# Opening the first two weight units together, by pairs of x's chunks, in a two-block transformer kernel

## The diff under test

Unit 1's weights are issued right after the first pair of x's chunks, ahead of the other three. ScalarE splits unit 1 after the first pair of chunks (before: after the fourth chunk), and VectorE makes its low part, between the second and the third chunk; GpSimd starts with unit 2, once all low parts of x are made. TensorE takes chunks 0 and 1 of unit 0, chunks 0 and 1 of unit 1, chunks 2 and 3 of unit 0, and so on. ScalarE splits unit 2 after two of the eight squares instead of after all. The mean's matmul comes after 12 of the 24 matmuls of the third unit. Two weight splits instead of three stand ahead of the logarithm on ScalarE.

```diff
--- before.py
+++ after.py
@@ -389,6 +389,8 @@
             load(0)
             for c in range(0, NCH, 2):
                 eng.dma_start(x[:, c:c + 2, :], x_t[:, c:c + 2, :]).then_inc(sem(f"x_in{c // 2}"), 16)
+                if c == 0:
+                    load(1)
             kv0 = U0["fox_kv"]
 
             def head_strips(c):
@@ -405,7 +407,7 @@
 
             conv0 = U0["conv"]
 
-            for v in range(1, NU):
+            for v in range(2, NU):
                 if v == U0["qkv0"] + 8:
                     eng.wait_ge(sem("unit_done"), U0["qkv0"])
                     eng.wait_ge(sem("rows_stored"), 16 * 4)
@@ -460,7 +462,22 @@
                 u, q = U0[f"ffn{f}_in"], split_base[f"ffn{f}"]
                 before = x0[(None, "wo0", "sb_o", "fox_o")[f]] if f else 0
 
+                def begin():
+                    first, second = (unit_steps(u + k, bank[k][:, :], a_hi, a_lo, split_base["ffn0_norm"]) for k in range(2))
+                    for c in range(0, NCH, 2):
+                        advance(first, 6)
+                        advance(second, 6)
+                    eng.wait_ge(sem("const_in"), 16)
+                    third = unit_steps(u + 2, bank[2][:, :], a_hi, a_lo)
+                    advance(third, 12)
+                    mean("ffn0")
+                    advance(third)
+                    advance(unit_steps(u + 3, bank[3][:, :], a_hi, a_lo))
+
                 def body(i):
+                    if f == 0 and i == 0:
+                        begin()
+                        return
                     for k in range(4):
                         if i:
 
@@ -469,9 +486,7 @@
                             eng.wait_ge(sem("x_done"), before + 4 + k + 1)
                         unit(u + k, 4 * i, bank[k][:, :], a_hi, a_lo, K8,
                              parts=split_base[f"ffn{f}_norm"] if k == 0 else None).then_inc(sem("unit_done"), 1)
-                        if f == 0 and i == 0 and k == 0:
-                            eng.wait_ge(sem("const_in"), 16)
-                        if k == (1 if f else 2) and i == 0:
+                        if k == 1 and i == 0:
                             mean(f"ffn{f}")
                 groups(eng, f"ffn{f}_in", 4, body, first=1)
                 v, xb = U0[f"ffn{f}_out"], x0[f"ffn{f}_out"]
@@ -1250,19 +1265,20 @@
                         if k % 2 == 0:
                             eng.wait_ge(sem(f"x_in{k // 2}"), 16)
                         act(a_hi[:, k, :], x[:, k, :], ACT.Copy, scale=vcol("ffn0", k)).then_inc(sem("hi_done"), 1)
-                        if k == 3:
+                        if k == 1:
                             split(1)
                     eng.dma_start(con[:, 2 * P:], con_d[:, 2 * P:]).then_inc(sem("const_rest"), 16)
                     for k in range(NCH):
                         if k >= 2:
                             eng.wait_ge(sem("x0_added"), k - 1)
                         act(squares[k % 2][:, :], x[:, k, :], ACT.Square).then_inc(sem("x0_squared"), 1)
-                    split(2)
+                        if k == 1:
+                            split(2)
                     eng.wait_ge(sem("eps_set"), 1)
                     eng.wait_ge(sem("table_stored"), 16)
                 u, q = U0[f"ffn{f}_in"], split_base[f"ffn{f}"]
 
-                early = 2 if f else 3
+                early = 2
 
                 def body(i):
                     if isinstance(i, int) and i == 0:
@@ -1807,6 +1823,10 @@
                     eng.tensor_tensor(w_lo[0][:, 0:K8 * P], raw[0][:, 0:K8 * P], w_hi[0][:, 0:K8 * P].bitcast(F32),
                                       ALU.subtract).then_inc(sem("w_lo_ready"), 1)
                     for k in range(NCH):
+                        if k == 2:
+                            wait("w_hi_ready", 2)
+                            eng.tensor_tensor(w_lo[1][:, 0:K8 * P], raw[1][:, 0:K8 * P], w_hi[1][:, 0:K8 * P].bitcast(F32),
+                                              ALU.subtract).then_inc(sem("w_lo_ready"), 1)
                         wait("hi_done", k + 1)
                         eng.scalar_tensor_tensor(out=a_lo[:, k, :], in0=x[:, k, :], scalar=vcol("ffn0", k),
                                                  in1=a_hi[:, k, :].bitcast(F32), op0=ALU.mult, op1=ALU.subtract)\
@@ -2429,11 +2449,12 @@
                 for v in range(a, min(b, NU)):
                     rest(v)
 
-            eng.wait_ge(sem("w_lo_ready"), 1)
-            rests(1, 2)
+            eng.wait_ge(sem("w_lo_ready"), 2)
+            eng.wait_ge(sem("lo_done"), 2 + NCH)
+            rests(2, 3)
             eng.wait_ge(sem("table_ready"), 2)
             eng.dma_start(table_d[:, :], table[:, :]).then_inc(sem("table_stored"), 16)
-            rests(2, 12)
+            rests(3, 12)
             eng.wait_ge(sem("table_stored"), 16)
             for h in range(0, NH, 4):
                 src = bass.AP(tensor=table_d, offset=h * 1024, ap=[[1024, 4], [0, P], [1, 1024]])
```

## The program it belongs to

```python
def rmsnorm(x, g):
    xf = x.astype(jnp.float32)
    y = xf * lax.rsqrt(jnp.mean(xf * xf, axis=-1, keepdims=True) + EPS)
    return (y * g.astype(jnp.float32)).astype(x.dtype)

def swiglu_ffn(h, w_in, w_out):
    a, b = jnp.split(h @ w_in, 2, axis=-1)
    return (jax.nn.silu(a) * b) @ w_out

x = x + 0.5 * swiglu_ffn(rmsnorm(x, ffn1_norm_g[l]), ffn1_w_in[l], ffn1_w_out[l])
```

## Baseline

| | before |
|---|---|
| time, median of 3 runs | 2896.8 us (2895.25 to 2897.96) |
| the profiled execution's own time / its span | 2897.79 us / 2896.0 us |
| TensorE (PE) busy | 2840.5 us, 98% of the span |
| VectorE / ScalarE / GpSimd busy | 45% / 40% / 39% |
| first product of a weight unit starts at | 9.07 us |
| mean granted clock of TensorE | 0.995 |

### Its profile

How to read it: one execution, slowest core, us unless ns; L and a number is a source line. 1 busy time by engine, 2 the same in 40 slices (tenths; PEclk the granted TensorE clock), 3 DMA queues, 4 the chain that set the end, 5 groups by cost and what they waited for, 6 DMA issues and landing times.

```text
span 2896.0 us, 33682 instructions
## 1 busy us (share of the span) xinstructions
PE 2840.5 (98%) x13518; PEld 2264.7 (78%) x13518; DVE 1289.8 (45%) x2073; ACT 1151.1 (40%) x1809; POOL 1115.0 (39%) x506
## 2 busy tenths in 40 slices
PE   8999999999998999999999999999999899999999
PEld 6888877777777888888887777888887567888887
DVE  4333343555554356334334345334337555534423
ACT  4332223455544544333225454233235455323223
POOL 3444442312224434444432224444443243444442
PEclk9999999999999999999999999999999999999999
DMA  4443241222222222323221112223322333222322
GB/s 142 150 141 131 90 151 61 79 77 72 76 86 95 95 73 95 95 98 110 99 79 53 57 44 94 96 95 115 101 84 86 95 111 103 95 95 96 118 92 80
DMA packets 83363, 275.53 MB, mean 95 GB/s; under 512 B 14183, under 2 KB 20583, under 8 KB 82568
## 3 DMA queue, kind: packets, MB, share of 16 engines
q1 hardware_dynamic: 73292, 257.10, 27.0%
q0 software_dynamic: 9440, 15.16, 1.5%
q10 hardware_dynamic: 476, 1.12, 0.1%
HBM read 271.13 MB, written 10.58 MB: 97 GB/s over the span
## 4 chain that ended last, share of the span: by engine, by line
PE 87%; DVE 7%; ACT 3%; issue 1%; DMA 1%; SPq 0%; POOL 0%; DVEq 0%; ACTq 0%; POOLq 0%
PE bank L448 19%; PE bank L450 19%; PE bank L449 19%; PE bank L664 6%; PE bank L668 6%; PE bank L666 6%; PE bank L691 2%; PE bank L916 1%; PE bank L718 1%; PE bank L732 1%; DVE tmp L1774 1%; PE bank L885 1%; PE bank L1055 1%; DMA raw<-in_w 1%; PE bank L946 1%
## 5 line engine op out<-in xcount | busy, mean ns | idle before, releaser
L2424 POOL TENSOR_TENSOR w_lo<-raw,w_hi 128x1024 fp32r<-128x1024 f32 (+1 forms) x423 | 1077.6, 2550 | 1649.5 <-ACT w_hi L1203 1649.5
L1203 ACT ACTIVATE w_hi<-raw 128x1024 fp32r<-128x1024 f32 (+1 forms) x424 | 469.5, 1108 | 1239.3 <-PE bank L450 1094.2
L448 PE MATMUL bank<-a_hi,w_hi 128*128 128x512 f32 x1752 | 692.4, 395 | 13.7 <-DVE a_lo L1811 5.6
L450 PE MATMUL bank<-a_lo,w_hi 128*128 128x512 f32 x1752 | 684.9, 391 | 0.0
L449 PE MATMUL bank<-a_hi,w_lo 128*128 128x512 f32 x1752 | 684.8, 391 | 0.0
L448 PEld LDWEIGHTS bank<-a_hi,w_hi 128*128 128x128 f32 x1752 | 330.8, 189 | 90.1 <-issue 7.2
L449 PEld LDWEIGHTS bank<-a_hi,w_lo 128*128 128x128 f32 x1752 | 330.8, 189 | 71.8 <-issue 3.3
L450 PEld LDWEIGHTS bank<-a_lo,w_hi 128*128 128x128 f32 x1752 | 330.7, 189 | 69.2
L664 PE MATMUL bank<-a_hi,w_hi 128*128 128x512 f32 x712 | 287.9, 404 | 2.3 <-issue 0.8
L668 PE MATMUL bank<-a_lo,w_hi 128*128 128x512 f32 x712 | 285.2, 401 | 0.0
L666 PE MATMUL bank<-a_hi,w_lo 128*128 128x512 f32 x712 | 280.0, 393 | 0.0
(11 more groups left out here) (331 smaller groups left out, 3444.3 us busy)
## 6 DMA issues: line engine op xcount, KB each, us to landing
raw<-in_w SPq DMA_DIRECT2D x360, 512.0 KB, 3.4
raw<-in_w SPq DMA_DIRECT2D x64, 704.0 KB, 4.0
bias_rows<-bias_table POOLq DMA_DIRECT2D x4, 2048.0 KB, 29.9
strip<-bias_rows SPq DMA_DIRECT2D x16, 448.0 KB, 4.2
cw<-in_cw POOLq DMA_DIRECT2D x4, 1024.0 KB, 6.0
terms<-forget_cumsum SPq DMA_DIRECT2D x8, 512.0 KB, 8.3
terms<-forget_cumsum SPq DMA_DIRECT2D x8, 384.0 KB, 6.9
x<-in_x_t SPq DMA_DIRECT2D x4, 512.0 KB, 7.4
```

The costliest lines, as they stand in the source:

```text
L448: mm(dst, high[:, w], hi[:, kbase + b], start=start and b == 0, stop=False)
L450: last = mm(dst, high[:, w], lo[:, kbase + b], start=False, stop=stop and b == nk - 1)
L1203: act(w_hi[v % 3][:, 0:nk * P], raw[v % 5][:, 0:nk * P], ACT.Copy).then_inc(sem("w_hi_ready"), 1)
L2424: eng.tensor_tensor(w_lo[v % 5][:, 0:nk * P], raw[v % 5][:, 0:nk * P], w_hi[v % 3][:, 0:nk * P].bitcast(F32), ALU.subtract).then_inc(sem(" ...
```

## On the chip

The kernel needs nearly the same time, 0.33% less.

The kernel took 2886.47 us in the median (7 runs, 2885.17 to 2888.43) against 2896.05 us before (7 runs, 2894.55 to 2897.96): 9.6 us less, a ratio of 0.9967 with a 95% interval of 0.9957 to 0.9978. The profiled execution's own time is 2885.37 us, its span 2883.5 us.

What follows compares the result with a forecast made beforehand. TensorE, busy 98% of the span, was taken as the bound, so only its idle and slow stretches could be won: 6.26 us of waits + 4.5 us of clock = 10.8 us off 2896.8, or 2886.0 us, range 2883.5 to 2889.5.

Steps and rivals of the forecast that it cites:

- three waits of TensorE: TensorE's idle times in the first 50 us, at units 0, 2 and the fifth; all would go, 6.26 us in all.
- the 0.73 us at unit 2: TensorE's wait at unit 2; would go because unit 2's low part starts some 10 us earlier, 0.73 us.
- the half clock: TensorE's slow clock after its waits in units 0 and five; costs of 2.86 and 1.65 us would go, 4.5 us.
- the third wait: TensorE's 1.94 us at the fifth unit; would go with the mean some 9 us earlier and ScalarE's root not behind a third split.
- the first wait: TensorE's 3.59 us in the middle of unit 0, from ScalarE's stop for weights and GpSimd's overlap with VectorE; would go.
- The slow start: TensorE's slow matmuls after 9 us, at the kernel's start; claimed to stay, so no gain was counted.
- each arriving 512 KB feeds both units: Units 0 and 1: a pair of x's chunks gives 12 matmuls instead of 6, helping remove the 3.59 us wait.
- the weights no longer block the chunks: ScalarE: its 2.87 us wait for unit 1's weights no longer precedes x's fifth chunk, helping remove the 3.59 us.
- GpSimd stays out until x is split: GpSimd's 2.35 us low part no longer overlaps VectorE's four low parts of x (4.39 us), helping remove the 3.59 us.

## Afterwards

### Why the prediction was right in its sum, and which of its steps was not needed

The time was forecast as 2886.0 us and measured as 2886.47 us. The gain was 9.6 us (6.2 to 12.5 with 95%) against a forecast of 10.8; the time came out closer than the gain because the kernel before, timed again beside it, took 2896.05 us and not 2896.8.

**The waits.** The prediction was that three waits of TensorE, 3.59, 0.73 and 1.94 us, would go. All three went: after the change TensorE does not wait between its first product and the end of the fifth weight unit. For the 0.73 us at unit 2 the reason given was an earlier low part of that unit. GpSimd did start it at 16.75 us instead of 26.96, but no run put this back alone.

**The clock.** The prediction put 4.5 us on the half clock behind the first and the third wait. The trace of before bears out the size: behind the first wait 13 matmuls took 5.71 us, and behind the third 9 took 3.60 us, where at full pace a matmul takes 0.227 us; that is 4.3 us lost. Over the whole kernel the same 13518 matmuls took 5.2 us less busy time, and the fifth unit ended at 40.32 instead of 50.84 us, 10.5 us sooner against a sum of 10.8.

Two terms were left out, and that they point opposite ways is luck. The slow start (matmuls 0.43 us apart from the first product on) was taken as fixed and isn't: 12 slow matmuls instead of 9, and a first product at 9.32 instead of 9.07 us, together 3 x 0.2 + 0.25 = 0.85 us lost in that trace. And a wait cost more than its idle time: the matmuls around the three waits of before started 3.98, 1.12 and 2.33 us apart, 6.75 us more than at full pace against 6.26 us of idle time. The half clock behind the third wait is not a price of the wait alone: with the mean put back after the whole third unit, and three weight splits ahead of ScalarE's root, the wait returned with the same 1.94 us, the clock stayed at 1.00, and the kernel took 2889.28 us.

**What removed the first wait: the step that was not needed.** The prediction named the cause of this wait rightly: ScalarE stops for unit 1's weights ahead of x's fifth chunk, and GpSimd's low part then slows VectorE's. But for its going it counted three things together: each arriving 512 KB feeds both units, with 12 matmuls for a pair of chunks instead of 6; the weights no longer block the chunks; GpSimd stays out until x is split. The first is not needed. With TensorE taking unit 0 whole and then unit 1, the kernel took 2887.31 us with no wait; with the transfers in the old order as well and unit 1 split after x's last chunk, it took 2886.11 us with no wait.

The main cause of the gain is that ScalarE no longer stops ahead of x's fifth chunk for weights that come last. In the trace of before the wait that this stop led to cost 3.59 us and the slow matmuls behind it 2.8 us more (13 in 5.71 us), over half of the 10.5 us. With TensorE's order, the transfers and GpSimd's making of unit 1's low part as in the kernel before, and only ScalarE's split of unit 1 moved behind x's last chunk (besides the new places of the mean, of unit 2's split and of its low part), no wait was left, and the kernel took 2886.21 us, 10.3 less than the kernel before.

**Why that stop was so dear.** It took two things together. With ScalarE's stop put back while VectorE makes unit 1's low part, TensorE waited 1.09 us and no slow clock followed. In the kernel before, the stop also pushed x's fifth low part into GpSimd's weight split: it took 2.40 us instead of 0.74, the wait was 3.59 us, and the clock stood at 0.50 for the 5.71 us after it. The longer low part is 1.66 of the 2.50 us between the two waits; the rest comes from when the weights and the first product came in the two traces.

With unit 1's low part given back to GpSimd in the new order, one low part of x took 2.13 us in the same way; in both traces the low part so met ended about 0.55 us after GpSimd's instruction. The Trainium skill (GPSIMD Engine Reference, Specifications) says that GpSimd's SBUF interface is shared with VectorE and contended where a VectorE instruction has two SBUF inputs; the trace agrees: that low part reads x and its high part, both in SBUF, and took three times as long under the overlap. VectorE's sum of squares after the change, with one input in PSUM, stayed at 0.70 us while GpSimd made unit 2's low part (16.75 to 19.15 us):

```profile
17.69 0.70 DVE L1846 TENSOR_TENSOR bank<-bank,rstd 128x512 f32<-128x512 f32 x1
```

**The mean.** That its earlier place and the two splits ahead of the root remove the third wait was right: undoing both brought 1.94 us of wait and a fifth unit that ended at 42.40 instead of 40.32 us. The two were not tried apart. In that trace the third split, which starts when the third unit ends (28.41 us), is what held the root until 30.78 us; the mean's matmul had started at 28.15 us.

### What to carry to other kernels

Look first at the engine whose queue of work holds an instruction that waits for the last transfer: everything behind it waits too, and moving that one instruction back can be worth as much as rearranging transfers and TensorE's work (10.3 us against 9.6 here, which the scatter does not tell apart). When a wait looks long, ask which of its parts is the wait and which is another engine slowing down the work that ends it; here the latter was 1.66 of 3.59 us. And where variants differ by about a microsecond, subtract the first product's time and the slow start before comparing them.

### What the runs showed of the hardware

- The slow start of TensorE varied from 5 to 14 matmuls between the eight kernels here, at 0.2 us each: up to 1.8 us, as much as the differences between variants. The Trainium skill (TensorE: Matmul & The Clock Gate, What's actually happening) says that the number of slow matmuls at a kernel's start varies between runs of the same kernel. The traces agree as far as they go: they are of different kernels, one execution each.
- The same wait of 1.94 us was followed by a granted clock of 0.55 over 3.6 us in one kernel and of 1.00 in another. One of 1.09 us was followed by full pace, and one of 3.59 us by a clock of 0.50.
- In the slow start itself the record of the clock reads 1.00, while matmuls start 0.43 us apart, as they do where it reads 0.50. The spacing is the safer reading there. The window of the slow start after the change (length, busy us and count of PE, PEld, DVE, ACT and POOL, then clock, DMA share, GB/s):

```profile
8.50:14.00 5.50, 4.68 (x11) 3.57 (x12) 4.74 (x7) 4.84 (x8) 0.00 (x0) 1.00 1.03 422
```
